# Moving work across four stage boundaries of a hybrid decoder layer on eight cores

## What was changed

- `pool_att`: the low-rank weights `wlr` are loaded ahead of the two `xT` blocks, on a signal of their own.
- `pe_att`: a new function `first_linear` makes the low-rank product and both value products of GLA tile 0 ahead of the last chunk's division; the division then turns through two PSUM banks and not four. `pe_gla` no longer waits for the end of the attention.
- `next_block`: the low-rank product of a block is made a tile sooner.
- `turn_out("s")` stands after the value products of tile 47 and not at the end of tile 46.
- `dve_gla`: three clears move from ahead of the gate weights' split to tile 1.
- After the last tile's `state`, PE makes the first two `og` products ahead of `turn_out(63)`.
- Down: `pt_load(j + 2)` stands ahead of the waits of tile j's add; the DVE's wait for `lnp3` stands at the first use and not ahead of the loop.

```diff
@@ pool_att
             pool.wait_ge(FULL, last_step(CHUNKS[15]))
+            q.dma_start(out=wlr[:].rearrange("p k a n -> p (k a n)"), in_=wlr_d).then_inc(*gwl_in.tick("lr", 16))
             for c in range(2):
                 q.dma_start(out=xT[:, c], in_=xg_d[11 - c].rearrange("p (k t) -> p k t", k=8)).then_inc(*xg_in[c].tick(c, 16))
-            q.dma_start(out=wlr[:].rearrange("p k a n -> p (k a n)"), in_=wlr_d).then_inc(*gwk_in.tick("lr", 16))
@@ pe_att
+            def first_linear():
+                pe.wait_ge(xg_in[0], 0); pe.wait_ge(gwl_in, "lr")
+                ps = PS.take(pe, ("lr", 0), (6,))
+                for k in range(4):
+                    for g in range(4):
+                        ins = t_.matmul(ps[g * 32:(g + 1) * 32, 0:512], wlr[:, k + 4 * (g % 2), g // 2, :], xT[:, 0, k + 4 * (g % 2), :], start=k == 0, stop=k == 3)
+                ins.then_inc(*PS.full(("lr", 0)))
+                pe.wait_ge(gwv_in, 0); pe.wait_ge(DONE, ("preS", 0, 0))
+                for h, ring in enumerate(((7,), (1,))):
+                    ps = PS.take(pe, ("v", 0, h), ring)
+                    for k in range(8):
+                        ins = t_.matmul(ps[:, 0:512], xT[:, 0, k, 0:128], wv[:, k, h * 512:(h + 1) * 512], start=k == 0, stop=k == 7)
+                    ins.then_inc(*PS.full(("v", 0, h)))
...
                     c, lo, hi = columns(ck, s)
+                    if ck.n == 15 and s == 0:
+                        first_linear()
                     pe.wait_ge(rden_ok, c); pe.wait_ge(tabb_in, "all")
                     for pr in range(4):
-                        ps = PS.take(pe, ("rd", c, pr), (4, 5, 6, 7) if ck.n == 15 else (4, 5))
+                        ps = PS.take(pe, ("rd", c, pr), (4, 5))
@@ next_block
-            n = gate_block(i + 2) if i + 2 < NTL else None
-            return n if n != gate_block(i + 1 if i + 1 < NTL else i) else None
+            n = gate_block(i + 3) if i + 3 < NTL else None
+            return n if n != gate_block(i + 2 if i + 2 < NTL else i) else None
@@ pe_gla
-            over_att(pe)
-            pe.wait_ge(gset_ok, "ones"); pe.wait_ge(amask_in, "all"); pe.wait_ge(w1_ok, "all")
+            pe.wait_ge(amask_in, "all")
...
-            low_rank(0, 0)
             pl = None
             gate(0, 0)
             for i in range(NTL):
...
-                value(i, 0)
+                if i > 0:
+                    value(i, 0)
...
+                if i == 47:
+                    turn_out("s")
...
-                if i == 46:
-                    turn_out("s")
             p = NTL - 1
-            turn_qk(p); turn_out(p - 1); own_scores(p); outputs(p); state(p); turn_out(p)
+            turn_qk(p); turn_out(p - 1); own_scores(p); outputs(p); state(p)
+            gate_products(pe, 0, 0, (2, 3, 4, 5, 6)); gate_products(pe, 0, 1, (2, 3, 4, 5, 6))
+            turn_out(p)
@@ dve_gla
-            v.memset(onesb[:], 1.0)
-            v.memset(qbd[:], 0.0)
-            v.memset(qmb, 0.0).then_inc(*gset_ok.tick("ones"))
...
+                if i == 1:
+                    cleared()
@@ merge
+        def gate_products(pe, f, c, ring):
+            lo, hi = NCH[c]
+            pe.wait_ge(wgf_in[f % 2], f)
+            ps = PS.take(pe, ("og", f, c), ring)
+            for k in range(8):
+                ins = pe.i.matmul(ps[:, 0:hi - lo], wgf[:, f % 2, k, :], xcols(k, c), start=k == 0, stop=k == 7)
+            ins.then_inc(*PS.full(("og", f, c)))
@@ pool_down
                     j = i - 3
+                    if j + 2 < NDT:
+                        pt_load(j + 2)
                     pool.wait_ge(ln_b, ("y", j)); pool.wait_ge(lnp3_in, 3)
                     x = x1b(j)
                     pool.i.tensor_tensor(x, x, lnpv[3], op=ALU.add).then_inc(*ln_ok.tick(("y", j)))
-                    if j + 2 < NDT:
-                        pt_load(j + 2)
@@ dve_down
-            dve.wait_ge(lnp3_in, 3)
             for i in range(NDT + 3):
                 if i < NDT:
                     sums(i)
                 if i >= 3:
+                    dve.wait_ge(lnp3_in, 3)
                     normal("y", i - 3, sty, lnpv[2])
```

More of the change, by code:

```diff
@@ L867, in dve_att @@
                         v.tensor_tensor(dd, dd, pd, op=ALU.add).then_inc(*PS.done(kd))
-        gwk_in = sig("gwk_in"); gwv_in = sig("gwv_in"); gwq_in = sig("gwq_in"); wgf_in = [sig("wgf_in0"), sig("wgf_in1")]; ind_in = sig("ind_in"); gmask_in = sig("gmask_in"); gconst_in = sig("gconst_in")
+        gwk_in = sig("gwk_in"); gwl_in = w0_in[0]; gwv_in = sig("gwv_in"); gwq_in = sig("gwq_in"); wgf_in = [sig("wgf_in0"), sig("wgf_in1")]; ind_in = sig("ind_in"); gmask_in = sig("gmask_in"); gconst_in = sig("gconst_in")
         xg_in = [sig(f"xg_in{i}") for i in range(4)]
@@ L895, in next_block @@
         def next_block(i):
-            n = gate_block(i + 2) if i + 2 < NTL else None
-            return n if n != gate_block(i + 1 if i + 1 < NTL else i) else None
-        gbuf = lambda c: c % 2 if c not in ("s", "x47") else 0
+            n = gate_block(i + 3) if i + 3 < NTL else None
+            return n if n != gate_block(i + 2 if i + 2 < NTL else i) else None
+        gbuf = lambda c: 0 if c in ("s", "x47") else c % 2 if c < 12 else (c + 1) % 2
         spb_of = lambda i: sspb if i == "s" else spb[:, i % 2, :]
@@ L1000, in low_rank @@
                     n, src = 512, lambda k: xT[:, xbuf(c), k, :]
-                pe.wait_ge(gwk_in, 0)
                 ps = PS.take(pe, ("lr", c), ring(at))
@@ L1015, in gate @@
                 c = gate_block(i)
-                pe.wait_ge(DONE, ("lr", c))
+                pe.wait_ge(DONE, ("lr", c)); pe.wait_ge(w1_ok, "all"); pe.wait_ge(gwk_in, 0)
                 j = gate_part(i)
@@ L1165, in pe_gla @@
                     gate(i + 1, i)
-                value(i, 0)
+                if i > 0:
+                    value(i, 0)
                 if pf:
                     turn_qk(p)
-                value(i, 1)
+                if i > 0:
+                    value(i, 1)
+                if i == 47:
+                    turn_out("s")
                 if i - 2 >= F0:
@@ L1202, in act_gla @@
             over_att(act)
-            act.wait_ge(gset_ok, "ones"); act.wait_ge(gconst_in, "all")
+            act.wait_ge(gconst_in, "all")
             def low_rank(c):
@@ L1353, in act_gla @@
                 if i == 46:
-                    norms("s"); turn_out("s")
+                    norms("s")
             p = NTL - 1
@@ L1361, in build_program @@
         GLR_BEFORE[0], GLR_BEFORE[1], GLR_BEFORE["s"], GLR_BEFORE[2] = None, None, last_gate(0), "s"
-        GLR_BEFORE["x47"], GLR_BEFORE[12] = last_gate(10), F0
+        GLR_BEFORE["x47"], GLR_BEFORE[12], GLR_BEFORE[13] = last_gate(10), last_gate(11), F0
         SPB_BEFORE = {i: ([i - 2] if i >= 2 else []) for i in range(NTL)}
@@ L1369, in dve_gla @@
             over_att(dve)
-            v.memset(onesb[:], 1.0)
-            v.memset(qbd[:], 0.0)
-            v.memset(qmb, 0.0).then_inc(*gset_ok.tick("ones"))
-            dve.wait_ge(gset_ok, "ones"); dve.wait_ge(gconst_in, "all")
+            dve.wait_ge(gconst_in, "all")
             v.tensor_copy(wgk[:], wgkf[:]).then_inc(*w1_ok.tick("hi"))
@@ L1381, in dve_gla, with cleared @@
             v.scalar_tensor_tensor(wgk[:], wgkf[:], gsplit[:, 2:3], wgk[:], op0=ALU.mult, op1=ALU.add).then_inc(*w1_ok.tick("all"))
+            def cleared():
+                v.memset(onesb[:], 1.0)
+                v.memset(qbd[:], 0.0)
+                v.memset(qmb, 0.0).then_inc(*gset_ok.tick("ones"))
+                dve.wait_ge(gset_ok, "ones")
             def low_rank(c):
@@ L1599, in pe_merge @@
             for f in range(8):
[L1600 to L1605, removed]
+                for c in range(2 if f == 0 else 0, 5):
+                    gate_products(pe, f, c, ALL8)
             for f in range(8):
```

## What the kernel has to compute

```python
h = x @ w_in
gq, gk, gv, gg, g_lr, dq, dk, dv, gate_a, gate_b = jnp.split(h, SPLIT_AT, axis=-1)
logd = jax.nn.log_sigmoid((g_lr @ w_gk_b + b_gk).astype(jnp.float32)) / GLA_NORMALIZER  # low rank: 1024 -> 16 -> 512
o, S = gla_recurrence(gq.reshape(...) * (GLA_DK ** -0.5), gk.reshape(...), gv.reshape(...), logd.reshape(...), s0)
o = o * lax.rsqrt(jnp.mean(jnp.square(o), -1, keepdims=True) + NORM_EPS) * gla_norm
o = o * jax.nn.silu(gg.reshape(B, T, GLA_HEADS, GLA_DV))
ya = o.reshape(B, T, GLA_V) @ w_br_gla
yb = dilated_attention(qs, keys, vals, offs, q_block).reshape(B, T, DIL_WIDTH) @ w_br_dil
m = jax.nn.sigmoid(gate_a) * ya + jax.nn.sigmoid(gate_b) * yb
x = layer_norm(ALPHA * x + m @ w_out, ln1_g, ln1_b)
f, conv_new = conv_ffn(x, conv_prev, w_up, conv_w, conv_b, w_down)
x = layer_norm(ALPHA * x + f, ln2_g, ln2_b)
x = layer_norm(ALPHA * x + jax.nn.sigmoid(x @ w_ple_gate) * (pe @ w_ple_proj), ln3_g, ln3_b)
```

## Baseline

| what | value |
|---|---|
| time, median of 3 | 2178.97 us (2177.12 to 2292.33) |
| profiled execution: time, span of its slowest core | 2172.28 us, 2171.2 us |
| PE / DVE / ACT / POOL busy | 1996.6 / 1271.9 / 942.2 / 424.8 us |
| granted TensorE clock, cores | 0.967 to 0.973 |
| spans of the cores | 2153.9 to 2171.2 us |
| GLA's first and the merge's first PE product start at | 559.08 and 1188.28 us |

### One profiled run, no edit

The page is one execution under the profiler, slowest core; times in us unless marked ns, Lnnn a source line. Parts: engine busy times, 40 slices in busy tenths (PEclk is TensorE's granted clock), DMA queues, the critical chain, the costliest instruction groups (busy, mean ns, idle before and its releaser), DMA issues.

```text
span 2171.2 us, 45890 instructions; the slowest of 8 cores (2153.9 to 2171.2 us)
## 1 busy us (share of the span) xinstructions
PE 1996.6 (92%) x16675; PEld 1099.4 (51%) x16675; DVE 1271.9 (59%) x2215; ACT 942.2 (43%) x1767; POOL 424.8 (20%) x520
## 2 busy tenths in 40 slices
PE   4989999998799999999998999999799999979994
PEld 3656666665345555446664444444344444434441
DVE  1455466565455555557675433339666666469996
ACT  1343333233344444446665322227655555334443
POOL 3434444433100000000000000005200000024333
PEclk8999999998799999999998999999999999989997
DMA  9575552613868788876572532115553212512221
GB/s 151 113 157 123 104 122 62 128 38 53 150 137 174 162 171 165 162 152 121 99 135 70 94 64 42 28 34 178 165 89 60 40 32 38 99 56 83 68 77 62
DMA packets 73422, 220.28 MB, mean 101 GB/s; under 512 B 8818, under 2 KB 35314, under 8 KB 64116
## 3 DMA queue, kind: packets, MB, share of 16 engines
q0 software_dynamic: 37248, 137.74, 37.1%
q1 hardware_dynamic: 35956, 79.61, 11.2%
HBM read 315.36 MB, written 39.70 MB: 164 GB/s over the span
## 4 chain that ended last, share of the span: by engine, by line
PE 65%; DVE 10%; issue 9%; DMA 9%; ACT 3%; POOL 2%; DVEq 0%; SPq 0%; ACTq 0%; POOLq 0%
PE ps L1011 15%; PE ps L1900 14%; PE ps L1616 9%; PE ps L561 7%; PE ps L568 5%; PE ps L1604 3%; DMA scr_x<-sb_xr 2%; DMA sb_aw<-wdil 1%; PE ps L1030 1%; ACT sb_P L723 1%; DMA sb_lnp<-lnp 1%; PE ps L590 1%; DVE sb_r L2173 1%; PE ps L1151 1%; DMA sb_xa<-xa 1%
## 5 line engine op out<-in xcount | busy, mean ns | idle before, releaser
L1900 PE MATMUL ps<-sb_xT,sb_r 128*128 128x512 bf16 x1280 | 279.5, 379 | 0.0
L561 PE MATMUL ps<-sb_xa,sb_aw 128*128 128x256 bf16 (+1 forms) x2048 | 226.7, 268 | 24.7 <-DMA sb_xa<-xa 22.9
L1011 PE MATMUL ps<-sb_r,sb_xT 128*128 128x512 bf16 x1008 | 234.7, 384 | 6.3 <-DVE sb_khat L1454 6.3
L561 PEld LDWEIGHTS ps<-sb_xa,sb_aw 128*128 128x128 bf16 x2048 | 187.0, 99 | 59.4 <-issue 31.9
L1900 PEld LDWEIGHTS ps<-sb_xT,sb_r 128*128 128x128 bf16 x1280 | 124.4, 98 | 146.3
L1011 PEld LDWEIGHTS ps<-sb_r,sb_xT 128*128 128x128 bf16 x1008 | 97.9, 99 | 123.8 <-issue 17.5
L568 PE MATMUL ps<-sb_aw,sb_xa 128*128 128x512 bf16 x576 | 138.1, 384 | 18.1 <-DVE sb_rtmp L774 10.7
L773 DVE TENSOR_TENSOR sb_rtmp<-ps,sb_tab 128x512 f32<-128x512 f32 (+1 forms) x128 | 83.8, 655 | 102.2 <-PE ps L561 98.0
L1425 DVE CAST sb_vb<-ps 128x512 bf16<-128x512 f32 x64 | 44.2, 691 | 157.9 <-PE ps L1011 157.9
L1982 DVE SCALAR_TENSOR_TENSOR sb_cacc<-sb_attnT,sb_cw,sb_cacc 128x512 f32<-128x512 f32 x88 | 66.1, 751 | 104.7 <-ACT sb_cacc L1951 104.7
L779 DVE TENSOR_TENSOR sb_P<-sb_P,sb_mask 128x1024 bf16<-128x1024 bf16 x96 | 66.0, 687 | 103.4 <-ACT sb_P L723 103.4
(11 more groups left out here) (304 smaller groups left out, 3844.3 us busy)
## 6 DMA issues: line engine op xcount, KB each, us to landing
sb_xT<-xg POOLq DMA_DIRECT2D x16, 1024.0 KB, 14.7
sb_kvKA<-ka POOLq DMA_DIRECT2D x16, 1024.0 KB, 10.4
sb_kvVA<-va POOLq DMA_DIRECT2D x16, 1024.0 KB, 16.5
sb_xa<-xa POOLq DMA_DIRECT2D x8, 1280.0 KB, 10.0
sb_kvKB<-kb POOLq DMA_DIRECT2D x16, 640.0 KB, 19.8
sb_kvVB<-vb POOLq DMA_DIRECT2D x16, 640.0 KB, 22.7
sb_r<-wu POOLq DMA_DIRECT2D x20, 512.0 KB, 5.3
sb_xr<-xr SPq DMA_DIRECT2D x17, 512.0 KB, 4.8
```

The source lines that it names most:

```text
L561: ins = t_.matmul(ps[:, a * 256:a * 256 + n], w[0][:, k, (2 * qd + a) * 128:(2 * qd + a + 1) * 128], src(k), start=k == 0, stop=k == 7)
L1011: ins = t_.matmul(ps[:, 0:512], x_of(i, k), w(k), start=k == 0, stop=k == 7)
L1900: ins = t_.matmul(ps[:, 0:n], w[:, f % 2, k, col:col + 128], xcols(k, c)[:, 0:n], start=k == 0, stop=k == 7)
```

## Timing with the edit

Change in run time: -1.4%.

The kernel after takes 2147.59 us (median of 4 runs, 2144.69 to 2149.71) against 2178.05 us before: a ratio of 0.9861, with a 95% interval of 0.9841 to 0.9880. That is 30.5 us less, inside the range of the prediction and 8.5 us more than the 22 us that it forecast. The ratio leaves out one much slower run of the kernel before (2292.33 us).

A forecast was written before the change was run, and what follows sets the result against it. PE, busy 92% of the span, was taken to bound the kernel nearly everywhere. Terms 11 + 3 + 3.5 + 3 + 4 + 2 gave about 26 us, cut to 22 us for returning waits: 2157 us, range 2145 to 2171.

The forecast's parts named there:

- the largest term: Down stage, first sum: PE stands 11.79 us behind the DVE's early wait for last norms' parameters; moving it saves 11 us.
- The earlier load of the embedding's input: Down stage, last tiles: loading the embedding's input earlier should take about 3 us from them.
- The sample's turn: Linear attention, decode sample's output: making its turn later hides perhaps 2 us.
- The merge's two products: Merge, last turn: two gate products, 6.06 us, fill the first hole, push the turn back some 2.5 us; saves about 3.5 us.
- The low-rank products a tile sooner: Linear attention's gate products: removes most of 8.5 us in 9 waits, less the two at the start; saves 4 us.
- The attention's end: Products ahead of the last division fill 5.66 us of idleness; PE stays slow in both orders; saves 3 us.
- The discount: Whole kernel: some of the summed gain of about 26 us comes back as other waits, leaving 22 us.
- The way in which it could have ended slower: Attention's end and down stage: later division lengthens uncovered chain 5 us, down wait swapped for embedding's weights; about 2184 us.

## Afterwards

### Why the prediction was right, and which of its sizes were not

The change fills holes on PE's own path, and it made the kernel 30.5 us faster (2178.05 to 2147.59 us, ratio 0.9861, 0.9841 to 0.9880). The prediction added the idle time of each hole to some 26 us, took 4 us off and said 22 us, with a range of 2145 to 2171 us that held the time. The direction and the largest term were right. That the total came as near as it did is partly luck: one term of 3 us was worth nothing, and the others were put too low, above all because a hole was priced by its idle time alone.

**The main cause is the down stage.** Its DVE waited for parameters of a norm that comes three tiles later, and PE stood 11.79 us behind it on the slowest core. The prediction gave 11 us. In the whole change the stretch from the stage's first down product to the first turn of a normed tile went from 40.90 to 29.35 us, 11.55 less, and with the rest of the stage it is 14.50 us, nearly half of the 31.0 us by which the median span of the cores fell. With this wait alone moved the kernel had a ratio of 0.9928 (0.9911 to 0.9944), with the earlier load of the embedding's input as well 0.9912 (0.9882 to 0.9941), where the whole change has 0.9861.

**The earlier load of the embedding's input** was put at 3 us. Added to the moved wait it took 5.95 us out of the stretch from the first turn to the end (252.15 to 246.20 us). PE had waited for that input at the last tiles (9.86 and 5.68 us on the slowest core), which is where the prediction looked, and for fractions of a us at middle tiles. With PE's hole gone these waits held the stretch at 252.15 us (252.80 before) and kept what the clock had given from showing; with the earlier load they were gone, every interval between the middle turns was 14.3 us, and on one core 9.3 us of waiting for the DVE stayed at the last tiles. In the whole change the stretch is 249.85 us, where the DVE waited 4.6 us in all for the residual's rows on one core; why they landed later is open.

**A hole costs the slow clock behind it too.** That is the step the sum left out. Behind these holes PE starts again at the low level, 1.2 GHz: in the down stage the mean granted clock was 0.72 of 2.4 GHz from 1906 to 1930 us before, hole and first turn together, and 1.00 for nearly the same work after, and 16 products took 3.61 us instead of 5.08. When the down stage's hole was filled with products whose results nobody reads, all waits left in place, four cores kept the high level (3.61 us for the 16) and the four on which 3.2 to 4.1 us of idleness remained did not (4.32 to 5.27 us). By the Trainium skill (TensorE: Matmul & The Clock Gate, "HAM oscillation — how this bites in real kernels"), work behind an idle gap is paid for again at the slow clock; these traces agree. But with the hole filled the rest of the stage was no shorter (253.60 us, 252.80 us before), and with the hole removed by the moved wait hardly (252.15 us); only the earlier load of the embedding's input brought 246.20 us. What the clock gives back is kept only where PE sets the pace.

**The sample's turn** (the transposition of the decode sample's output) was put at "perhaps 2 us". It cost waits of 2.69 and 1.25 us and then 5.76 us for 16 products that take 3.62 us. With the turn moved behind those products the first wait is gone, and the stretch from the first to the last gate product shortened by 4.50 us, of which 2.14 us are the clock's.

**The merge's two products** (its first 16 instructions, put ahead of the linear attention's last turn) were put at 3.5 us; alone they shortened their stretch by 5.15 us, in the whole change by 4.60 us. The account of the idle time was right: waits of 3.36 and 1.78 us became one of 1.67 us, 3.47 us less. The rest is the clock's: the first 16 products took 4.62 us instead of 6.06 on the slowest core of each kernel and the turn 0.61 us instead of 1.01.

**The low-rank products a tile sooner** (each gate product waits for the factor that ACT and DVE make from them) were put at 4 us. Alone they gave a ratio of 0.9966 (0.9949 to 0.9982), 5.05 us in their stretch: the gate products' waits for the factor fell from 8.5 us in 9 to 3.4 us in 2, and 1.2 us of waits for the DVE's tile `khat` went with them.

**The attention's end is the step that failed.** The change makes the low-rank product and tile 0's value products ahead of the attention's last division. The prediction said that PE keeps its slow level in both orders, and that the difference of the two would be 3 us. This part alone gave 1.0009 (0.9989 to 1.0029). First, the products moved ahead of the division do raise the clock: with this part alone 16 value products took 5.64 us instead of 6.15, and the division 5.44 us from start to end instead of 7.30. Second, moving independent work ahead of the division pushes back the chain that starts behind it (split of the gate weights, low-rank factor, gate, softplus, its halves), and takes away the work that had covered its second half. A wait of 5.66 us and one of 1.74 us became two of about 4.2 and 4.1 us, and the clock fell again in them, so that the next 8 products took 3.39 us instead of 1.89. PE works more ahead and idles more behind; from the attention's last products to the third gate product it is 27.1 us against 27.3. Only the whole change, which has the next block's low-rank product in that place as well, gets a little more done in as long (27.0 us with that product inside, on its slowest core). That the two parts help each other is read from the timelines; it wasn't run as a pair.

**The discount** of 4 us for waits that would come back isn't settled by the total. Put together from the stretches that each part touches, the parts alone give 3.25 us more for the attention's end, 5.70 less for the low-rank products, 9.65 less for turn and merge and 18.60 less for the down stage, 30.7 us in all, and the median span fell by 31.0 us. But two differences cancel in this: in the linear attention's first stretches the whole change gained 10.40 us and the parts alone 6.95, and in the down stage it gained 14.50 us and the parts alone 18.60, so there some waits did come back. By the ratios the parts add up to some 39 us, with an uncertainty of about 10 us (an estimate from their four intervals).

The way in which it could have ended slower was that the division, pushed back, lengthens the uncovered chain behind it by 5 us to the first decays, while the down stage swaps its wait for one on the embedding's weights. Neither came. With the attention's part alone the division ended 13.7 us behind the start of the attention's last products instead of 9.1, but the first gate product followed it in 4.2 us instead of 9.3, as the low-rank product was made already and the three clears no longer stood ahead of the split of the gate weights, and the first decays began 23.0 us behind that start instead of 25.2. The embedding's weights, loaded beside the parameters, were there when PE came to them.

### What to carry to other kernels

Price a hole on TensorE's path by its idle time and by the slow products behind it, and check that nothing else sets the pace afterwards: the second part came to 2.1 us where PE set the pace and to nothing where a small load was issued late. Look for waits that stand ahead of a loop though only a later pass needs them; one such line, moved alone, shortened its stretch by 12.15 us. Before moving independent work ahead of a serial step, follow the chain that starts behind this step and ask what will cover it then.

### What the runs showed of the hardware

- TensorE's granted clock fell behind short idle times. On the slowest core of the kernel before, at the sample's turn, it is 0.99 up to 961.2 us and 0.50 from there to 968 us: the low level begins right behind a wait of 2.69 us that follows products of 512 columns, and ahead of the next wait of 1.25 us. With the first of the two waits gone, the second left the clock high. In the run with the filled hole, 0.3 to 2.2 us of idleness left it high on four cores, and it fell on the four with 3.2 to 4.1 us. The Trainium skill (TensorE: Matmul & The Clock Gate, "What's actually happening") says that the gate has only two settings, 1.2 and 2.4 GHz, chosen by how busy PE has been; the products of 512 columns agree, as 8 of them took 3.39 us at the low level and 16 took 3.61 us at the high one.
- A transfer of the last norms' parameters issued with 3.5 MB of weights ahead of it took 25.18 us to land, while later in the same stage the residual's rows, as large as each of these parameter loads (512 KB), took 3.1 to 5.2 us.
